# Feed-forward output units split into two token halves, 256 columns at a time

### Which function is being tuned?

```python
def conv_ffn(h, w_in, conv_w, conv_b, w_out):        # D_FF = 2816
    u = h @ w_in
    ...
    a, gate_in = jnp.split(c, 2, axis=-1)
    return (jax.nn.silu(a) * gate_in) @ w_out

h = h + conv_ffn(rms_norm(h, norm_ffn[layer]), ...)          # twice
x = x + sq_relu_mlp(rmsnorm(x, norm_mlp[layer]), ...)        # twice, D_FF_2 = 4096
```

### What does the change do?

Output units that don't close their layer take the tokens in two halves. For each half the unit makes all its products for both output tiles with 256 moving columns, and both tiles' results of one half lie side by side in one bank. So each such unit has 96 matmuls of 256 columns in place of 48 of 512, and each weight tile is loaded twice. After the first half a new semaphore lets VectorE add that half to `h`, and the second half is added after the unit; `d_free` is given after the second addition. There are 40 such units: 4 in each of 2 phases of the two gated layers, and 4 in each of 3 phases of the two squared-ReLU layers.

```diff
+        w_first_half = sem("w_first_half")
...
+        halves_before = totals(layers, {k: 4 * (len(OUTER[k]) - 1) for k in OUTER})
...
+            def project_by_halves(u, x, ks, i):
+
+                unit_arrives(u, i)
+                s = u % 2
+                for half in range(2):
+                    tokens = slice(half * (SEQ // 2), (half + 1) * (SEQ // 2))
+                    for o in range(2):
+                        for k in range(ks):
+                            parts = tuple(part[:, tokens] for part in x(k))
+                            last = product(D[:, 2 * s + half, o * (SEQ // 2):(o + 1) * (SEQ // 2)],
+                                           columns(s, (o * ks + k) * P), parts, k == 0, k == ks - 1)
+                    if half == 0:
+                        last.then_inc(w_first_half, 1)
+                last.then_inc(w_used, 1)
...
                         with pe.Fori(0, 2) as i:
                             for j in range(2):
-                                project(u0 + j, x_mid(slot), ks=ks, i=i)
+                                if name == LAST_PHASE[kind]:
+                                    project(u0 + j, x_mid(slot), ks=ks, i=i)
+                                else:
+                                    project_by_halves(u0 + j, x_mid(slot), ks, i)
...
+            def residual_by_halves(u, t, before, i):
+
+                s = u % 2
+                for half in range(2):
+                    if half == 0:
+                        dve.wait_ge(w_first_half, before + 1 + 2 * i)
+                    else:
+                        used(u, i)
+                    tokens = slice(half * (SEQ // 2), (half + 1) * (SEQ // 2))
+                    tiles = h[:, bass.ds(2 * t, 2), tokens]
+                    both = D[:, 2 * s + half, :].rearrange("p (o t) -> p o t", o=2)
+                    ins = nc.vector.tensor_tensor(tiles, both, tiles, ALU.add)
+                ins.then_inc(d_free[s], 1)
...
                                 split_low(u0 + j + 1, i)
-                                residual(u0 + j, 2 * i + j, i)
+                                halved = halves_before[l] + 4 * list(OUTER[kind]).index(name) + j
+                                residual_by_halves(u0 + j, 2 * i + j, halved, i)
```

### What does the profiler show before the change?

One profiled execution on the slowest core, in us unless ns is written; L12 is line 12 of the kernel. 1 busy time (PEld: TensorE's weight loads), 2 busy tenths in 40 slices (PEclk: granted clock), 3 DMA queues, 4 the chain that ended last, 5 costly groups with the idle time before them and its releaser, 6 DMA issues.

```text
span 2389.1 us, 30420 instructions
## 1 busy us (share of the span) xinstructions
PE 2321.5 (97%) x11616; PEld 1836.2 (77%) x11616; DVE 1288.7 (54%) x1690; ACT 955.4 (40%) x1401; POOL 446.0 (19%) x431
## 2 busy tenths in 40 slices
PE   9999999999999989999999999999999999999998
PEld 7775668888888658888887668888888757888887
DVE  6447646664546666665456864333346585433333
ACT  4328853443323473343334353322324763322222
POOL 0003434110005125110004034200122004211010
PEclk9999999999999999999999999999999999999999
DMA  5221002222233112322223212222222202222222
GB/s 187 106 71 36 2 4 89 102 91 102 88 105 108 42 37 88 106 88 95 98 89 131 71 54 88 105 89 106 93 101 100 86 5 84 88 106 88 106 101 76
DMA packets 31494, 203.80 MB, mean 85 GB/s; under 512 B 4260, under 2 KB 5288, under 8 KB 7720
## 3 DMA queue, kind: packets, MB, share of 16 engines
q1 hardware_dynamic: 30104, 199.37, 23.5%
q10 hardware_dynamic: 1296, 3.15, 0.4%
HBM read 200.41 MB, written 2.10 MB: 85 GB/s over the span
## 4 chain that ended last, share of the span: by engine, by line
PE 86%; DVE 6%; ACT 5%; issue 2%; POOL 1%; DMA 0%; SPq 0%; POOLq 0%; ACTq 0%; DVEq 0%
PE D L585 74%; PE X L696 3%; PE D L710 3%; PE D L718 2%; ACT prob L1331 1%; DVE w_lo L1671 1%; ACT w_hi L1124 1%; ACT prob_t L1124 1%; PE X L702 1%; DVE prob L2007 1%; PE X L821 1%; PE X L651 0%; DMA w_raw<-in_weights 0%; DVE xg L1699 0%; DVE conv_out L1825 0%
## 5 line engine op out<-in xcount | busy, mean ns | idle before, releaser
L585 PE MATMUL D<-xg,w_hi 128*128 128x512 f32 x3184 | 988.5, 392 | 4.6 <-DVE w_lo L1671 2.7
L585 PE MATMUL D<-mid,w_hi 128*128 128x512 f32 x2308 | 713.7, 390 | 16.7 <-DVE mid L1671 6.9
L585 PEld LDWEIGHTS D<-xg,w_hi 128*128 128x128 f32 x3184 | 597.8, 188 | 133.3 <-issue 5.8
L585 PE MATMUL D<-xg,w_lo 128*128 128x512 f32 x1592 | 620.6, 390 | 0.0
L1671 DVE TENSOR_TENSOR w_lo<-w_raw,w_hi 128x2048 fp32r<-128x2048 f32 (+2 forms) x210 | 459.7, 2190 | 288.5 <-ACT w_hi L1124 288.4
L1124 ACT ACTIVATE w_hi<-w_raw 128x2048 fp32r<-128x2048 f32 (+2 forms) x210 | 355.9, 1695 | 594.1 <-PE D L585 590.3
L585 PEld LDWEIGHTS D<-mid,w_hi 128*128 128x128 f32 x2308 | 433.1, 188 | 111.0 <-issue 12.0
L585 PE MATMUL D<-mid,w_lo 128*128 128x512 f32 x1154 | 449.7, 390 | 0.0
L585 PEld LDWEIGHTS D<-xg,w_lo 128*128 128x128 f32 x1592 | 299.6, 188 | 62.9
L1733 DVE TENSOR_TENSOR h<-D,h 128x1024 f32 (+1 forms) x71 | 86.9, 1224 | 352.8 <-PE D L585 352.7
L585 PEld LDWEIGHTS D<-mid,w_lo 128*128 128x128 f32 x1154 | 216.9, 188 | 45.5
(11 more groups left out here) (284 smaller groups left out, 1811.0 us busy)
## 6 DMA issues: line engine op xcount, KB each, us to landing
w_raw<-in_weights SPq DMA_DIRECT2D x184, 1024.0 KB, 4.8
h<-in_x SPq DMA_DIRECT2D x4, 512.0 KB, 7.5
out_y<-h SPq DMA_DIRECT2D x4, 512.0 KB, 2.9
w_raw<-in_weights SPq DMA_DIRECT2D x2, 512.0 KB, 6.8
inv_cnt<-in_inv_cnt ACTq DMA_DIRECT2D x1, 1024.0 KB, 4.8
cos<-in_cos ACTq DMA_DIRECT2D x3, 256.0 KB, 4.8
sin<-in_sin ACTq DMA_DIRECT2D x3, 256.0 KB, 5.2
vec<-in_vec SPq DMA_DIRECT2D x1, 272.0 KB, 2.8
```

What stands on the lines that cost most here:

```text
L585: last = nc.tensor.matmul(out, w[a], x[b], start=start and k == 0, stop=stop and k == 2)
```

### How long did it take before?

| quantity | value |
|---|---|
| time, median of 3 runs | 2395.28 us (2393.46 to 2395.41) |
| span of the profiled execution | 2389.1 us |
| PE busy | 2321.5 us, 97%, 11616 matmuls |
| PEld busy | 1836.2 us, 77%, 11616 loads |
| DVE busy | 1288.7 us, 54% |
| ACT busy | 955.4 us, 40% |
| POOL busy | 446.0 us, 19% |
| mean granted TensorE clock | 0.993 |

### What was expected?

The prediction took TensorE to bound the kernel where the change acts: earlier additions give nothing, and narrow matmuls add 1920 x 13.4 ns = 26 us, for 2421 us, likeliest between 2400 and 2448.

### Faster or slower?

The kernel now needs 0.85% more time.

The changed kernel takes 2414.24 us (median of 4 runs, 2412.61 to 2417.96) against 2394.37 us for the kernel before, which ran beside it (2393.13 to 2395.41). The ratio is 1.0085, with a 95% interval of 1.0073 to 1.0097, or 17 to 23 us. The profiled execution's span is 2411.3 us, 22.2 us longer than that of before, at a mean granted clock of 0.994.

The account below looks back on a forecast made before the run.

Parts of the forecast that it names:

- The excess stays per matmul at 256 columns: In halved output units, 13.4 ns beyond columns stays per matmul: 120 ns each, 240 ns for the pair replacing 226.7.
- worse case: In halved units, fp32r weight loads hide less well behind 256 columns: 130 ns per matmul, 64 us in all.
- The other side: In halved units, loads' 111 ns pace sets the distance: pair 222 ns, saves 9 us, 2386 us; chance of faster 0.06.
- Earlier additions have nothing to give: In the first squared-ReLU layer, no wait for split weights or free banks breaks TensorE's piece; VectorE waits for TensorE.
- The sum of 26 us: Over forty output units, going from 1920 to 3840 matmuls costs 1920 x 13.4 ns = 26 us.

### Why was the prediction right, and where its sum was too large?

**The main cause: each extra fp32r matmul, with a weight load of its own, costs 13.4 ns beyond its columns.** The kernel took 2414.2 us against 2394.4. The change turns 1920 matmuls of 512 columns into 3840 of 256. Columns in all stay the same, but what each matmul costs on top is paid twice. In the first squared-ReLU layer, which TensorE runs in one unbroken piece before and after, the piece grew from 348.22 to 355.94 us for 576 extra matmuls: 13.4 ns each, with a granted clock of 1.00 (2.4 GHz) in both. With only the matmuls narrowed, into the old banks and with the old single addition, the piece was 355.94 us again and the kernel took 2418.5 us against 2394.8 for the kernel before.

**The excess stays per matmul at 256 columns: right.** The prediction took the 13.4 ns that a matmul of 512 columns has beyond them for a cost of each matmul, and so expected 120 ns at 256 columns. In the trace of the changed kernel the loads follow each other at 120 ns (seven groups of three in 2.52 us):

```profile
1660.28 0.31 PEld L587 LDWEIGHTS D<-mid,w_hi 128*128 128x128 f32 x2
...
1662.80 0.31 PEld L587 LDWEIGHTS D<-mid,w_hi 128*128 128x128 f32 x2
```

With the tokens split into 384 and 128 instead, the distance at 384 columns was 173.3 ns, 13.3 beyond the columns. The prediction's worse case, loads that hide less well and 130 ns a matmul, did not come.

**The other side, that the loads' own pace of 111 ns sets the distance and the halves win 9 us: it didn't happen.** A floor near that pace exists: with the tokens split into 384 and 128 columns the matmuls of 128 took 112 ns each, where columns and 13.4 ns make 67, and the kernel took 2502.6 us. At 256 columns the sum of columns and excess, 120 ns, is still above the floor. That the floor comes from the loads is the likely reading: eight float32 loads ahead of the norm's one-column matmuls are 111 ns apart. No run changed the loads of the narrow fp32r matmuls alone. The Trainium skill (TensorE: Matmul & The Clock Gate, section LDWEIGHTS) gives a load of 128 columns as 128 / 1.2 = 107 ns. The distances of 111 and 112 ns are near that, but the trace records a single fp32r load as 188 ns long.

**Earlier additions have nothing to give: right.** With 512-column matmuls and each output tile added as soon as it was done, the kernel took 2394.1 us against 2394.8. The changed kernel does add earlier: in one unit the first half was added at 1654.26 us and the second at 1659.98. But VectorE's additions wait for TensorE, and TensorE waits for no bank there.

**The sum of 26 us counted four units too many.** The prediction read from one squared-ReLU layer that no wait breaks the halved phases, and it charged the 13.4 ns to all 40 units. In each of the four halved phases of the gated layers TensorE waits for the second unit's split weights, 1.16 us in the phase read. The first unit, 48 x 13.4 ns = 0.64 us longer, only shortens that wait, to 0.52 us. Thirty-six units pay: 36 x 48 x 13.4 ns = 23.2 us. On the page of the profile the idle time before the `mid` products fell by 2.5 us, from 16.7 to 14.2, close to 4 x 0.64 = 2.6. The pieces of the chain of waits come to nearly the same: 2 x 7.72 us in the squared-ReLU layers and 1.90, 1.91, 1.87 and 1.94 us in the gated phases are 23.1 us. The measured difference is 19.9 us, with 23 at the edge of its interval; that of the spans is 22.2. What remains between 23.1 and 22.2 lies outside these pieces, and other pieces moved by as much without a changed instruction in them: one of 720 matmuls went from 163.76 to 163.22 us, one of 240 from 54.67 to 56.28. It is left as scatter.

**Where the 13.4 ns come from stays open.** With packed bf16 operands from the mask tile in all output units (zeros as weights), the same instruction stream had 2.7 ns beyond its columns at 256 and 3.0 at 512, and the kernel took 2374.2 us against 2393.5 for the kernel before, in spite of the halves. So the excess goes with what the matmuls read, and not with their number alone. The Trainium skill (TensorE: Matmul & The Clock Gate, section Back-to-back issue gap) gives N / 2.4 + 2.5 ns for a warm matmul taken by itself, and about 131 ns per matmul at 512 columns for a stream of loads and matmuls. The packed bf16 stream, a load before every matmul, took 109.4 and 216.3 ns and so agrees with the formula, not with the 131 ns; the fp32r products, with 120 and 226.7 ns, agree with neither. Four-byte weight loads are one candidate (188 ns long, where bf16 loads take 97). But the excess is the same at 512 columns, which last longer than such a load, as at 256, which don't. Moving columns of four bytes are the other candidate, and the values differed too. No run parts them.

### What carries over to other kernels?

The matmul loops measured here, which fill TensorE, paid for each matmul an amount beyond its columns: 13.4 ns with fp32r operands, about 3 ns with packed bf16. Read it as the distance between matmuls in an unbroken stretch minus columns over clock, and multiply by the number that a split adds before hoping for overlap. Splitting a tile to release its first half sooner gains only where something on the path waits for that half: look for the idle time that the release would end. And check the first unit of each phase by itself: a wait behind it can swallow what the same unit costs elsewhere.

### What did the runs show of the hardware that was not expected?

- The distance between fp32r matmuls with a load each follows two branches: columns at 2.4 GHz plus 13.4 ns (226.7, 173.3 and 120 ns at 512, 384 and 256 columns), and a floor of 112 ns (at 128). By these numbers they meet near 237 columns, (112 - 13.4) x 2.4, which is an estimate.
- The upper halves of four-byte numbers, read as bf16 with a step of two elements, took 113.3 and 225.6 ns at 256 and 512 columns; packed bf16 took 109.4 and 216.3. The difference, 3.9 and 9.3 ns, grows with the columns. The strided run read real data and the packed one a constant tile with zeros as weights, so the step is the likely cause and not a shown one.
